# Memory queries projected last, the tile loop and a few waits reordered, and the sample's cached keys and values loaded from GpSimd's queue

### Which function is being tuned?

```python
z = h @ w_in                       # ca, cb, hq, hf, hi, hgate, mq: 512 columns each, then 3 x 1024 gate columns
u = ca * sigmoid(cb)               # branch A: causal depthwise convolution of width 31 over u,
c = silu(layernorm(conv(u)))       #   LayerNorm over its 512 channels, silu
p_conv = c @ w_conv_out
k, f = from hf;  q = silu(hq)      # branch B: S_t = diag(f_t) S_(t-1) + k_t v_t^T,  o_t = S_t^T q_t
p_hg = (rmsnorm(o) * silu(hgate)) @ w_hg_out
p_mem = softmax(mq @ mem_k^T / sqrt(128)) @ mem_v @ w_mem_out    # branch C: 4 heads, 256 memory rows
m = (g0 * p_conv + g1 * p_hg + g2 * p_mem) @ w_out               # g = sigmoid of the gate columns
x = x + rmsnorm(m);  f = (silu(h2 @ w_gate) * (h2 @ w_up)) @ w_down;  x = x + rmsnorm(f)     # h2 = rmsnorm(x)
```

### What does the change do?

- `act3(j)` is rotated by eight places, so that j = 0 starts at 164 KB and j = 14 at 156 KB; DVE's wait for the last prompt store moves from j = 0 to j = 14.
- The memory queries move on PE, in all groups, from before the values to after cb and ca (and "ut"), ahead of `memory_kv` and hgt. POOL loads their weight after ca's. In p0 the transpose of m1 follows that of m0 with no product between.
- On ACT the query copies move accordingly. `ln_root` follows the second value copy; `key_windows` 0 to 2 follow the cb tanh of j = 1 to 3, number 3 the first query copy; `ln_silu` moves from the cb loop to the query loop.
- On DVE the LayerNorm reciprocal becomes a function `ln_recip`; after `decay(3)` come gate 0, the reciprocal, gate 1, `ln_scale`, gates 2 and 3, and then the windows. In the tile loop the second half's probabilities and the output gate precede the state update.
- The sample's keys and values are issued by POOL: three before its eight state multiplications, two ahead of `bq` = 4 and two ahead of `bq` = 6 behind waits for state stores, scores and the first mix, the last after the loop. SP's list loses the eight issues and the waits that were there for them.

```diff
         def act3(j):
-            return rb(156 * KB + KB * j, 512)
+            return rb(156 * KB + KB * ((j + 8) % 22), 512)
...
-                if j == 0 and G.gi == 0:
+                if j == 14 and G.gi == 0:
                     dve.wait_ge(*h2_out.at(3))
...
                 if G.gi == 0:
                     norm_T("m0")
-                    pe.wait_ge(*w1_in["mq"].at(3))
                 else:
                     ln_sums(GROUPS[G.gi - 1])
-                for h in range(4):
-                    b = next_bank()
-                    mm(bank(b)[:, 0:Wg], feat("mq", h)).then_inc(*proj_done.up(G.name, "mq", h))
-                    held[b] = mq_ready.at(G.name, h)
                 if G.gi == 0:
                     norm_T("m1")
...
+                if G.gi == 0:
+                    pe.wait_ge(*w1_in["mq"].at(3))
+                for h in range(4):
+                    b = next_bank()
+                    mm(bank(b)[:, 0:Wg], feat("mq", h)).then_inc(*proj_done.up(G.name, "mq", h))
+                    held[b] = mq_ready.at(G.name, h)
                 if G.gi == 0:
                     memory_kv()
...
+                for h in range(4):
+                    act.wait_ge(*proj_done.at(G.name, "mq", h))
+                    if Pv and h == 0:
+                        act.wait_ge(*br_out[2].at(Pv.gi))
+                    act.copy(qT(G)[:, h, :], next_bank()[:, 0:Wg]).then_inc(*mq_ready.up(G.name, h))
+                    if h == 0:
+                        key_windows(3)
+                    if Pv:
+                        ln_silu(Pv, h)
...
                 decay(3)
+                gated(0)
+                if Pv:
+                    ln_recip(Pv)
+                gated(1)
                 if Pv:
                     ln_scale(Pv)
+                gated(2)
+                gated(3)
                 if G.kind == "p":
                     windows_a()
+                    windows_b()
                 else:
                     kends_s()
-                gated(0)
-                gated(1)
-                if G.kind == "p":
-                    windows_b()
-                gated(2)
-                gated(3)
...
                     if tt < len(nt):
                         norm_h(nt[tt], gA[:])
+                    probs(2 * tt + 1)
+                    o_gate(G, tt)
                     dve.wait_ge(*kv_done.at(G.name, tt))
...
                     dve.tensor_copy(Sbf[:], S32[:]).then_inc(*S_ready.up(G.name, tt))
-                    probs(2 * tt + 1)
-                    o_gate(G, tt)
...
             weights(W("q"), w1["q"], w1_in["q"])
             root(2, 1.0 / 1024, EPS)
-            weights(W("mq"), w1["mq"], w1_in["mq"])
             root(3, 1.0 / 1024, EPS)
...
             weights(W("ca"), w1["ca"], w1_in["ca"])
+            weights(W("mq"), w1["mq"], w1_in["mq"])
             weights(wmk, wkv[0], wkv_in, 0)
...
+                    def keys_in(q_):
+                        pool.dma_start(out=KTs[q_ % 2], in_=b_kt[:, 16 * q_:16 * q_ + 16, :]).then_inc(*kt_in[q_ % 2].up(q_))
+
+                    def values_in(q_):
+                        pool.dma_start(out=Vs[q_ % 2], in_=b_v[:, 8 * q_:8 * q_ + 8, :]).then_inc(*vs_in[q_ % 2].up(q_))
+
+                    pool.wait_ge(*conv_done.at("s", 1))
+                    pool.wait_ge(*br_out[0].at(3))
+                    pool.wait_ge(*bf_done["cache"].at(7))
+                    keys_in(0)
+                    values_in(0)
+                    keys_in(1)
                     for bq in range(8):
+                        if bq == 4:
+                            pool.wait_ge(*s_out[0].at(0))
+                            pool.wait_ge(*s_out[1].at(1))
+                            values_in(1)
+                            pool.wait_ge(*score_done.at("s", "at", 0))
+                            keys_in(2)
+                        if bq == 6:
+                            pool.wait_ge(*score_done.at("s", "at", 1))
+                            keys_in(3)
+                            pool.wait_ge(*mix_done.at("s", 0))
+                            values_in(2)
                         pool.wait_ge(*s0b_ready.at(bq))
...
+                    pool.wait_ge(*mix_done.at("s", 1))
+                    values_in(3)
                     o_root(G, 0)
...
-            sp.wait_ge(*conv_done.at("s", 1))
-            sp.wait_ge(*bf_done["cache"].at(7))
             sp.wait_ge(*bf_done["mix"].at(O_FGU - 4096))
-            keys_in(0)
-            values_in(0)
-            keys_in(1)
             sp.wait_ge(*proj_done.at("s", "hgt", 0))
             slice_in(0)
             state_store(0)
             state_store(1)
-            sp.wait_ge(*s_out[0].at(0))
-            sp.wait_ge(*s_out[1].at(1))
-            values_in(1)
             slice_in(1)
...
-            sp.wait_ge(*mix_done.at("s", 0))
-            keys_in(2)
-            values_in(2)
             slice_in(2)
...
-            sp.wait_ge(*mix_done.at("s", 1))
-            keys_in(3)
-            values_in(3)
             slice_in(3)
```

More of the change, by code:

```diff
@@ L978, in stage_proj @@
                     norm_evac("m0", memT[:, :, 0:128])
-                for h in range(4):
-                    act.wait_ge(*proj_done.at(G.name, "mq", h))
-                    if Pv and h == 0:
-                        act.wait_ge(*br_out[2].at(Pv.gi))
-                    act.copy(qT(G)[:, h, :], next_bank()[:, 0:Wg]).then_inc(*mq_ready.up(G.name, h))
-                    if Pv and h == 1:
+                for tt in range(len(G.tiles)):
+                    act.wait_ge(*proj_done.at(G.name, "v", tt))
+                    act.copy(vb(tt), next_bank()).then_inc(*v_ready.up(G.name, tt))
+                    if Pv and tt == min(1, len(G.tiles) - 1):
                         ln_root(Pv)
@@ L987, in stage_proj @@
                     norm_evac("m1", memT[:, :, 128:256])
-                for tt in range(len(G.tiles)):
-                    act.wait_ge(*proj_done.at(G.name, "v", tt))
-                    act.copy(vb(tt), next_bank()).then_inc(*v_ready.up(G.name, tt))
-                key_windows(0)
-                key_windows(1)
                 for j in range(4):
@@ L1311, in ln_center, with ln_recip @@
                     dve.tensor_tensor(LF(G, j), LF(G, j), mean, op=ALU.subtract).then_inc(*own(G.name, "cen", j))
+            def ln_recip(G):
+                dve.wait_ge(*root_ready.at(G.name))
+                dve.reciprocal(ln_var(G), ln_var(G)).then_inc(*own(G.name, "rln"))
             def ln_scale(G):
                 var = ln_var(G)
[L1315 to L1316 removed]
                 dve.wait_ge(*dve_step.at(G.name, "rln"))
```

13 lines of the change are left out of this document (3 added, 10 removed).

### Where does the old version spend its time?

The page is one execution under the profiler, slowest core; times in us unless marked ns, Lnnn a source line. Parts: engine busy times, 40 slices in busy tenths (PEclk is TensorE's granted clock), DMA queues, the critical chain, the costliest instruction groups (busy, mean ns, idle before and its releaser), DMA issues.

```text
span 1536.0 us, 23512 instructions; the slowest of 8 cores (1499.9 to 1536.0 us)
## 1 busy us (share of the span) xinstructions
PE 1282.6 (84%) x8260; PEld 642.7 (42%) x8260; DVE 653.5 (43%) x1017; ACT 513.0 (33%) x1087; POOL 214.9 (14%) x345
## 2 busy tenths in 40 slices
PE   2987787797797554449999899877999999999997
PEld 1444344344344333224444444443444444444445
DVE  5835756756756425124554555441122122212122
ACT  3546357356456335102232333241111101101111
POOL 6323213213223012000010110110000000000000
PEclk9997899898899776669999999999999999999999
DMA  9977927926916978950455522279111021020020
GB/s 210 176 127 116 150 42 115 158 39 111 152 43 86 150 215 279 317 190 1 124 125 139 148 83 72 92 228 359 56 69 42 1 98 40 1 110 28 1 89 29
DMA packets 47519, 176.98 MB, mean 115 GB/s; under 512 B 12251, under 2 KB 13275, under 8 KB 37405
## 3 DMA queue, kind: packets, MB, share of 16 engines
q1 hardware_dynamic: 37037, 128.80, 24.8%
q0 software_dynamic: 10368, 46.67, 22.7%
HBM read 182.86 MB, written 77.20 MB: 169 GB/s over the span
## 4 chain that ended last, share of the span: by engine, by line
PE 63%; DMA 17%; issue 6%; DVE 6%; ACT 4%; POOL 2%; SPq 1%; DVEq 0%; ACTq 0%; POOLq 0%
PE Q L477 49%; PE Q L872 11%; DMA br_d<-arena 9%; DMA h_d<-arena 2%; DMA arena<-w1ca 2%; DMA arena<-gains 2%; DVE S L1467 1%; DMA arena<-b_kt 1%; PE Q L602 1%; DVE stat L1439 1%; DVE arena L1430 1%; DMA x_d<-arena 1%; POOL arena L1647 1%; DVE arena L1451 1%; POOL stat L1622 1%
## 5 line engine op out<-in xcount | busy, mean ns | idle before, releaser
L477 PE MATMUL Q<-arena 128*128 128x512 bf16 (+3 forms) x5096 | 952.8, 348 | 155.4 <-ACT arena L983 40.8
L477 PEld LDWEIGHTS Q<-arena 128*128 128x128 bf16 x5096 | 462.3, 101 | 641.1 <-issue 209.6
L1609 DVE TENSOR_TENSOR arena<-arena,Q 128x512 bf16<-128x512 f32 (+1 forms) x110 | 66.6, 607 | 274.1 <-PE Q L477 263.0
L872 PE MATMUL Q<-arena 128*128 128x512 bf16 x748 | 162.3, 379 | 0.0
L1244 ACT ACTIVATE arena<-Q 128x512 f32<-128x512 f32 (+1 forms) x110 | 58.7, 533 | 293.7 <-PE Q L477 280.9
L1620 POOL TENSOR_SCALAR stat<-stat 128x1 f32<-128x1 f32 x70 | 18.8, 268 | 880.4 <-ACT arena L899 879.4
L1202 ACT ACTIVATE arena<-Q 128x512 f32<-128x512 f32 (+1 forms) x120 | 63.3, 533 | 200.7 <-PE Q L477 180.8
L1562 DVE SCALAR_TENSOR_TENSOR arena<-arena,Q 128x512 f32<-128x512 f32 (+1 forms) x120 | 70.8, 604 | 121.7 <-PE Q L477 64.5
L872 PEld LDWEIGHTS Q<-arena 128*128 128x128 bf16 x748 | 73.2, 98 | 88.0
L899 ACT ACTIVATE arena<-Q 128x1024 bf16<-128x1024 f32 x34 | 34.8, 1024 | 161.4 <-PE Q L872 119.0
L1591 DVE SCALAR_TENSOR_TENSOR arena<-Q,stat,gA 128x1024 f32<-128x1024 f32 x17 | 21.8, 1283 | 111.2 <-POOL stat L1622 111.2
(11 more groups left out here) (167 smaller groups left out, 1091.5 us busy)
## 6 DMA issues: line engine op xcount, KB each, us to landing
b_late<-w_late POOLq DMA_DIRECT2D x27, 1024.0 KB, 14.4
arena<-x_all SPq DMA_DIRECT2D x34, 512.0 KB, 5.1
arena<-b_late SPq DMA_DIRECT2D x10, 1024.0 KB, 15.1
arena<-b_late SPq DMA_DIRECT2D x8, 1152.0 KB, 14.8
x_d<-arena SPq DMA_DIRECT2D x17, 512.0 KB, 6.6
arena<-x_d SPq DMA_DIRECT2D x17, 512.0 KB, 3.2
y<-arena SPq DMA_DIRECT2D x17, 512.0 KB, 2.6
arena<-b_late SPq DMA_DIRECT2D x13, 512.0 KB, 15.1
```

The source lines that it names most:

```text
L477: ins = pe.matmul(out, lhsT=a, rhs=b, start=(start and i == 0), stop=(stop and i == n - 1))
L872: ins = pe.matmul(bank(b), lhsT=act3(j)[:, 128 * tt:128 * tt + 128], rhs=wfd[:, j, 512 * hf:512 * hf + 512], start=(j == 0), stop=(j == 21))
L1609: dve.tensor_tensor(act3(j)[:, 0:G.W], sg3(j % 2)[:, 0:G.W], bank(2 * (j % 2) + 1)[:, 0:G.W], op=ALU.mult).then_inc(*act_ready.up(G.name, j))
```

### What were the times without the change?

| | |
|---|---|
| median of three runs | 1537.09 us (1534.54 to 1542.28) |
| the profiled execution | 1537.55 us |
| its span, slowest core (core 3) | 1536.0 us |
| spans of the cores | 1499.9 (core 5) to 1536.0 us |
| mean granted clock of TensorE, core 3 | 0.927 |
| PE busy (matmul) | 1282.6 us, 84% |
| DVE, ACT, POOL busy | 43%, 33%, 14% |
| the chain that ended last | PE 63%, DMA 17%, issue 6%, DVE 6%, ACT 4% |

### What happened to the run time?

Change in run time: -3.8%.

The changed kernel takes 0.9624 of the time before (95% interval 0.9539 to 0.971): 1476.90, 1477.74 and 1492.06 us against a median of 1539.68 (1534.54 to 1546.51). The profiled execution of the changed kernel was disturbed on cores 6 and 7, which ran at a lower clock, so its views are read from core 3 and its means from cores 0 to 5. Core 3 is the core of the profile before; it was the slowest then (span 1536.0) and is the fastest now (1458.9), so its changes are larger than the means.

The account below looks back on a forecast made before the run. PE's waits, mainly on the query copy and gate product, plus a DVE, ACT and PE cycle in the prompt tile loops, bound it. 7.1 - 31.2 - 16.8 + 0.5 - 10 - 9.8 = -60.2 from 1537.55 gave 1478 us, range 1461 to 1505.

Parts of the forecast that it names:

- p0, +7.1: p0 projections: with queries late, PE idles 8.5 us before m1's transpose and restarts slowly; 7.1 us lost.
- Queries in p1 to p3, -31.2: Projections p1 to p3: late queries remove PE's stalls on the query copy (26.1 us) and three slow restarts; 31.2 us gained.
- the margin of 12 us: p1 projections: the attention output store lands at 188.3, the query copy is needed only at 200.5.
- the query wait returns: Rival: shorter tile loops bring casts closer together, the store lands later, query stalls return; 1509 us, chance 0.08.
- Tile loops, -16.8: Loops p0 to p2: probabilities and gate before the state update save 1.4 us in twelve tiles; bounds -24 and +6.
- p3, +0.5: p3's tile loop: three of four tiles have no row to normalise, so the later maximum is not hidden; 0.5 us lost.
- Sample, -10: Sample's keys and values from POOL fill idle DMA time, 7 us of the first gap, 3 of the second.
- FFN, -9.8: FFN start: waiting for the last prompt store at column 14 removes PE's 8.12 us stall and slow restart; at most 9.8.
- The late POOL queue: Rival: the sample's loads through POOL land late, deciding from 41.5 us a landing; slower, 1545 us, chance 0.06.
- The tile loop does not pay: Rival: DVE bounds the tile loop as in p3's arithmetic, so the 16.8 us are lost; 1495 us, chance 0.13.
- the sample gains nothing: Rival: the sample moves the same bytes and POOL's loads share the engines with SP's slices; 1488 us, chance 0.14.
- phase 2 starts with the gains' landing: Second phase: it was taken to begin only when the gains have landed, at 667.6 us.

Follow-up runs that it names:

- experiment 5: Changed kernel with p0's queries and their weights back between the transposes of m0 and m1; 0.9567 of the time before, 1476.2 to 1477.8 us.
- kernel 2: Changed kernel with the state update again ahead of the probabilities and output gate in the tile loop; 0.976 of the time before, 1494.5 to 1495.4 us.
- experiment 8: Changed kernel with POOL's two casts at the last tile of p0, p1 and p2 issued after the next group's fourth decay; 0.962 of the time before.
- experiment 6: Changed kernel with the state update first again only in tiles without a next tile to normalise (three of p3's four); 0.9574 of the time before.
- experiment 1: Changed kernel with the sample's keys and values issued by SP again, in SP's old order; 0.9669 of the time before, 1477.36 to 1485.04 us.
- experiment 11: Changed kernel with the sample's keys and values on SP, its first three loads ahead of the sixteen small stores; 0.9623 of the time before.
- experiment 4: Changed kernel with the FFN activations at their old place and the last prompt store awaited ahead of column 0; 0.9709 of the time before.
- experiment 7: Changed kernel with DVE's waits for the two gains moved to the second phase's second group; 0.9424 of the time before, 1454.06 to 1458.15 us.
- kernel 10: kernel 9 with POOL's casts spread 2, 2, 1, 1 over a group's tiles (2, 2, 2, 0 in p3); 0.9383 of the time before.
- kernel 9: Changed kernel with p0's queries early, p3's old order, gains awaited late, sample's convolution state loaded earlier; 0.9399 of the time before, median 1450 us.

### Why the prediction came out as it did

- **p0, +7.1.** Right in mechanism and size: 8.61 us of idle before m1's transpose (8.5 forecast), the stage +7.8 in the mean, and experiment 5 takes it away.
- **Queries in p1 to p3, -31.2.** Right on core 3 (-32.4, from 197.1 to 164.7); the mean is -25.2. Some 4 of these 7 us were not there to be won: I summed on core 3, and the mean before was 192.8. The other 3 are the step that failed, the margin of 12 us, which took the store's landing from before (37 us). On six cores the store is now 40 to 50 us under way, and four of them still wait in p1 or slow there (56 to 60 us, not 53.9). The shorter loops do that: in kernel 2, with the old loops and all else as changed, it lands after 31 to 38 us on all eight cores and p1 to p3 take 165.4. This is the rival "the query wait returns" in small; experiment 8 names the casts as its cause.
- **Tile loops, -16.8.** The mechanism holds (experiment 2), but the term was mis-sized: -22.4, near the good bound. I took one cycle (11.44, the shortest) for all. On core 3 the nine cycles fell from 107.0 to 91.8 us, 1.7 each, and the three last tiles by 10.8 together, 3.6 each. There the earlier gate gives 1.9 us; the other 1.7 are a restart of PE at half speed that no longer happens, which I counted only inside the cycle and only in the good bound. Before, PE waits 2.4 to 3.1 us for the last probabilities, and the next group's first products run at a clock of 0.50 to 0.59 behind 22 of the 24 last tiles (three groups, eight cores), 10.2 to 11.4 us from the maximum to the first tanh; behind the two others the clock stays at 1.00 and it takes 9.0. After, on cores 0 to 5, it waits 0.2 to 0.6 us and the clock is 1.00 behind all.
- **p3, +0.5.** +0.8 in the mean; +3.3 on core 3. Experiment 6 wins 1.3 back.
- **Sample, -10.** The size was right (-8.2; -9.0 in experiment 1), and so was what a gain is there: the idle transfer time fell by 9.1 us. Half of it lay where I read it, in the first 12 us (7.1 of 14.1). The step that failed is the price of 7 us for filling this gap: experiment 11 fills it on SP's queue alone and gains 1.6. On one queue that works in order loads and slices also stand behind waits that are not their own, and the transfers ran dry there instead; the second queue took that gap away, too. The Trainium skill (DMA: Bandwidth & Descriptors, section Rules for kernel authors) says that a second issuing engine brings no bandwidth and saves the sequencer's issue time; the trace agrees on bandwidth (92 us of transfers either way), but what was saved is more than issue time.
- **FFN, -9.8.** The stall is gone, but the term was that of a core that stood long: -8.2 on core 3, -5.9 in the mean, 5.7 in experiment 4.
- **The sum.** On core 3 the six terms come to -69, over all cores to -53; the time, which is the slowest core's, fell by 60 against the profiled execution in the two lower runs, by 45 in the third. That 1478 was met is in part luck: the loops gave 6 us more than I counted, while I had summed on the core that had most to gain. The cores drew together in the two lower runs (22 and 16 us apart, 36 before), not in the third (33).
- **Rivals.** The late POOL queue fell: its keys landed in 11.6 us in the median, far from the 41.5 where it would have decided. POOL's issues beside DVE's work took 0.54 to 0.60 us each; that DVE's two-port operations hold them up (the Trainium skill, SBUF — State Buffer, section SBUF: two separate sides) no run here shows. "The tile loop does not pay" and "the sample gains nothing" fell by experiments 2 and 1. That phase 2 starts with the gains' landing was read correctly, but taken as given; experiment 7 shows that this wait, the longest single one of PE (24.9 us before, 29.3 after), could go. Whether the keys' move still pays without it, no run shows.

### What carries over to other kernels?

Price a reordered loop over all its passes, first and last too: the same shift was worth twice as much in the last pass, where a shorter wait also spared the next stage a slow start. A margin against a transfer is only as good as the transfers beside it, and an edit that shortens the work between two bursts also shortens the time they have to drain. Before a load is moved to a second queue, list the waits that stand ahead of it on the first. When a chain ends in a load, ask first whether the wait for it stands where the data are used.

### What did the hardware show that I had not expected?

DMA queues on core 3 (packets, MB, share of the 16 engines' span), first the whole execution before, then after, from 510 to 608 us, the sample's transfers:

```profile
q1 hardware_dynamic: 37037, 128.80, 24.8%
q0 software_dynamic: 10368, 46.67, 22.7%
```

```profile
q1 hardware_dynamic: 5584, 22.15, 70.1%
q0 software_dynamic: 1152, 8.39, 24.5%
```

Before, the GpSimd queue (q0) carried only casts and weights that are cast: 0.227 x 1536.0 / 46.67 = 7.5 us of all engines per MB, against 0.248 x 1536.0 / 128.80 = 3.0 for SP's (q1). In the sample after, it carries nothing but the 8.39 MB of keys and values, which take 0.245 x 98 / 8.39 = 2.9 us per MB, beside 0.701 x 98 / 22.15 = 3.1 for SP's. (The MB are those that the profile counts, for a cast its bf16 result.) So it is the casting transfers that are dear here, not the queue, which fits that the store of p0 lands after 29 to 34 us in kernel 10 and after 39 to 52 in kernel 9, with one cast more beside it. The path is not it either: from 8 to 60 us before, when the queue brings the first weights, cast, straight into the core's memory, 5.45 MB take 70.3% of 52 us, 6.7 per MB. Whether the cast itself or the twofold bytes that it reads make the price, no run shows.
